# First attention's scores from stacked rounded halves instead of plain f32

**Trace summary.** The page is one execution under the profiler, slowest core; times in us unless marked ns, Lnnn a source line. Parts: engine busy times, 40 slices in busy tenths (PEclk is TensorE's granted clock), DMA queues, the critical chain, the costliest instruction groups (busy, mean ns, idle before and its releaser), DMA issues.

```text
span 2495.9 us, 28198 instructions
## 1 busy us (share of the span) xinstructions
PE 2433.6 (98%) x11057; PEld 1952.2 (78%) x11057; DVE 1708.5 (68%) x2247; ACT 991.9 (40%) x1332; POOL 164.0 (7%) x236
## 2 busy tenths in 40 slices
PE   7999899999999999999999999999999999999998
PEld 4876368888888888888778788888877787888887
DVE  7985687865658955668987785554699876733334
ACT  4244334522423522333855443122348554421221
POOL 0100240000000000000000000000001000000000
PEclk9999999999999999999999999999999999999999
DMA  8431003555552454553211235554532112223222
GB/s 331 174 115 59 17 30 119 191 182 202 177 208 82 161 182 164 173 174 125 91 62 56 79 107 163 175 185 150 178 120 78 53 47 85 101 78 117 87 89 86
DMA packets 67291, 315.42 MB, mean 126 GB/s; under 512 B 7223, under 2 KB 14775, under 8 KB 45144
## 3 DMA queue, kind: packets, MB, share of 16 engines
q1 hardware_dynamic: 41816, 221.34, 25.6%
q0 software_dynamic: 25344, 92.29, 11.5%
HBM read 311.50 MB, written 2.10 MB: 126 GB/s over the span
## 4 chain that ended last, share of the span: by engine, by line
PE 80%; DVE 11%; ACT 3%; issue 3%; DMA 2%; SPq 0%; POOL 0%; DVEq 0%; ACTq 0%
PE psum L780 22%; PE psum L782 22%; PE psum L781 22%; PE psum L1286 3%; PE psum L1011 2%; PE psum L1271 1%; DVE w_lo L2081 1%; DMA big<-in_ada_first 1%; PE psum L1067 1%; PE psum L1157 1%; PE psum L954 1%; DMA w_raw<-in_w 1%; PE psum L1342 1%; ACT w_hi L1468 1%; DVE cols L2404 1%
## 5 line engine op out<-in xcount | busy, mean ns | idle before, releaser
L2081 DVE TENSOR_TENSOR w_lo<-w_raw,w_hi 128x2048 fp32r<-128x2048 f32 (+1 forms) x192 | 419.0, 2183 | 320.7 <-ACT w_hi L1468 318.2
L780 PE MATMUL psum<-x_hi,w_hi 128*128 128x512 f32 x1568 | 617.0, 393 | 7.4 <-DVE w_lo L2081 5.3
L782 PE MATMUL psum<-x_hi,w_lo 128*128 128x512 f32 x1568 | 610.3, 389 | 0.0
L781 PE MATMUL psum<-x_lo,w_hi 128*128 128x512 f32 x1568 | 610.1, 389 | 0.0
L1468 ACT ACTIVATE w_hi<-w_raw 128x2048 fp32r<-128x2048 f32 (+1 forms) x192 | 350.5, 1825 | 490.2 <-DMA w_raw<-in_w 489.5
L781 PE MATMUL psum<-hidden_lo,w_hi 128*128 128x512 f32 (+1 forms) x971 | 375.4, 387 | 0.0
L780 PEld LDWEIGHTS psum<-x_hi,w_hi 128*128 128x128 f32 x1568 | 294.4, 188 | 73.4 <-DVE w_lo L2081 8.9
L780 PE MATMUL psum<-hidden_hi,w_hi 128*128 128x512 f32 (+1 forms) x907 | 351.2, 387 | 0.0
L782 PE MATMUL psum<-hidden_hi,w_lo 128*128 128x512 f32 (+1 forms) x907 | 350.5, 386 | 0.0
L781 PEld LDWEIGHTS psum<-x_lo,w_hi 128*128 128x128 f32 x1568 | 294.4, 188 | 63.6 <-issue 3.1
L782 PEld LDWEIGHTS psum<-x_hi,w_lo 128*128 128x128 f32 x1568 | 294.3, 188 | 61.3
(11 more groups left out here) (496 smaller groups left out, 3440.8 us busy)
## 6 DMA issues: line engine op xcount, KB each, us to landing
w_raw<-in_w SPq DMA_DIRECT2D x160, 1024.0 KB, 4.9
ada_w<-in_ada POOLq DMA_DIRECT2D x158, 512.0 KB, 3.9
w_raw<-in_w SPq DMA_DIRECT2D x32, 704.0 KB, 4.0
big<-in_ada POOLq DMA_DIRECT2D x18, 512.0 KB, 5.4
big<-in_ada_first SPq DMA_DIRECT2D x8, 1024.0 KB, 13.0
extra<-in_w_uq SPq DMA_DIRECT2D x8, 384.0 KB, 3.2
residual<-in_xT SPq DMA_DIRECT2D x2, 1024.0 KB, 6.8
cond_row<-in_c_row SPq DMA_DIRECT2D x4, 512.0 KB, 4.7
```

The source lines that it names most:

```text
L780: mm(o, w_h, x_h, start=first, stop=False)
L781: mm(o, w_h, x_l, start=False, stop=False)
L782: return mm(o, w_l, x_h, start=False, stop=last)
L2081: v.tensor_tensor(wl[:, r, 0:n], raw[:, r, 0:n], wh[:, r, 0:n].bitcast(f32), ALU.subtract).then_inc(w_split.sem, 1)
```

**Old kernel.**

- median of three runs: 2500.65 us (2497.95 to 2501.22)
- profiled execution, span: 2495.9 us
- TensorE busy: 2433.6 us, 98%
- VectorE busy: 1708.5 us, 68%
- ScalarE busy: 991.9 us, 40%
- GpSimd busy: 164.0 us, 7%
- first attention's scores run: from about 182 to 337 us of the span

**Task.**

```python
def _diff_attn(q, k, v, lam):
    s = jnp.einsum("bqhcd,bkhcd->bhcqk", q, k, preferred_element_type=jnp.float32) * (ATT_QK_DIM ** -0.5)
    p = jax.nn.softmax(s, axis=-1)
    w = p[:, :, 0] - lam * p[:, :, 1]
    return jnp.einsum("bhqk,bkhd->bqhd", w.astype(v.dtype), v)
```

**Change tried.** Query and key tiles of each component are stored again as f32r. For the component c of a head, `keys` holds the rounded high half in the component's own 64 rows and the low half in the other 64; `both` holds the rounded high half of the queries in both sets of rows; `low` holds the queries' low half in the component's rows and zeros in the others. The two matmuls then add high x high + high x low, and low x high. ScalarE writes the high halves (`split1`), VectorE the low halves and zeros (`low1`), for head 0 beside the v projection and for the others behind the blocks named in `SPLIT_BEHIND`. The key tiles take the room of the residual, which is therefore loaded a second time behind the last scores. The GpSimd padding is gone, `hidden2` has another place, and the causal mask's load shares the identity's semaphore.

```diff
--- before.py
+++ after.py
@@ -204,6 +204,7 @@
             return nc.alloc_sbuf_tensor_at(name, list(shape), dt, offset=where)
 
 
+        h_at = cursor[0]
         h = place("residual", [P, KD, T])
         first_at = cursor[0]
         first_home = place("first_rows", [P, CTX_ADA_N, ADA_COLS])
@@ -454,7 +455,14 @@
             pair = i // 8 + next_pair
             return (pair, now, late) if 0 < pair < HEADS2 // 2 else (pair, None, None)
         LRU_W = small[:, 0:4, :].rearrange("p a t -> p (a t)").rearrange("p (g n) -> p g n", g=16)
-        q_second = [big[:, 31, :], big[:, 30, :]] + [place("q_second%d" % hd, [P, T], at=xz_at + 4 * hd * T)[:] for hd in (2, 3)]
+
+        key_sets = [[rounded("keys%d%d" % (i, c), h_at + 4 * (3 * T * i + KEYS1 * c), KEYS1) for c in range(2)] for i in range(2)]
+        twice = [rounded("q_twice%d" % c, h_at + 4 * T * (6 + c)) for c in range(2)]
+        q_twice = [twice, [rounded("q_twice1%d" % c, big_tile(30 + c)) for c in range(2)],
+                   twice, [rounded("q_twice3%d" % c, xz_at + 4 * T * (2 + c)) for c in range(2)]]
+        low_homes = big_tile(28), big_tile(29), xz_at + 4 * T, big_tile(31)
+        q_low = [(rounded("q_low%d" % hd, big_tile(hd)), rounded("q_low1%d" % hd, low_homes[hd])) for hd in range(HEADS1)]
+        SPLIT_BEHIND = {0: (1, "q"), 1: (1, "k"), 4: (2, "q"), 5: (2, "k"), 8: (3, "q"), 9: (3, "k")}
         steps1 = [(hd, q) for hd in range(HEADS1) for q in range(T // P)]
 
         def rows1(n):
@@ -469,7 +477,7 @@
         u_cols, u_spec = ring_f[:, 0], (ring_f[:, 1], ring_f[:, 2])
         taps_diff = xz[:, 4:8, :]
 
-        hidden1, hidden2 = big[:, 27, 0:256], big[:, 31, 0:256]
+        hidden1, hidden2 = big[:, 27, 0:256], big[:, 27, 256:512]
         filter_w = staging
         k_spec = ([small[:, 6, :], small[:, 7, :], staging[:, 0, :], staging[:, 1, :]], [big[:, 27 + f, :] for f in range(4)])
 
@@ -567,7 +575,7 @@
             load(big[:, 30, :], a["v_bias"], "rope1_loaded")
             load_slot(mixed[1], 0)
             load(ident[:], a["ident"], "ident_loaded")
-            load(causal[:], a["causal"], "causal_loaded")
+            load(causal[:], a["causal"], "ident_loaded")
             load_stage(mixed[1], 1)
             load_stage(mixed[2])
             hy, out1 = mixed[3], mixed[4]
@@ -592,6 +600,10 @@
             load_slot(out1, 0)
             eng.wait_ge(S("fill_out").sem, fill_at["k", 1, 1, 1])
             load_slot(out1, 1)
+            eng.wait_ge(S("scores1").sem, 2 * len(steps1))
+            for half in range(2):
+                k4 = slice(4 * half, 4 * half + 4)
+                load(h[:, k4, :], a["xT"].rearrange("(k p) t -> p k t", p=P)[:, k4, :], "x_loaded%d" % half)
             eng.wait_ge(S("conv_out").sem, 4)
             load(cond_row[:], a["c_row"], "row_loaded")
             load_stage(out1, 2)
@@ -692,19 +704,6 @@
                 me.count(g.tensor_tensor(ur, ur, ss, ALU.subtract).then_inc(S("first_products").sem, 1), S("first_products"))
                 eng.wait_ge(*me.own())
 
-            def pad_queries(hd):
-
-                if hd < 2:
-                    eng.wait_ge(staging_used.sem, mixed[3].staged0 if hd else 1)
-                else:
-                    eng.wait_ge(slot_done.sem, mixed[4].slot0)
-                second = q_second[hd]
-                me.count(g.tensor_copy(second[64:128], big[64:128, hd, :]).then_inc(me.done.sem, 1), me.done)
-                me.count(g.memset(second[0:64], 0.0).then_inc(me.done.sem, 1), me.done)
-                eng.wait_ge(*me.own())
-                me.count(g.memset(big[64:128, hd, :], 0.0).then_inc(S("q_padded").sem, 1), S("q_padded"))
-                eng.wait_ge(*me.own())
-
             def load_columns(stages):
 
                 for st in stages:
@@ -715,8 +714,6 @@
                                 eng.wait_ge(x_ready.sem, KD)
                             if n in (ADA_PLACES - 1, EARLY_N):
                                 eng.wait_ge(S("row_made").sem, 1 if n < EARLY_N else 2)
-                            if n == 8:
-                                pad_queries(0)
                             if n == LATE_N + 2 * MODS_N:
                                 eng.wait_ge(S("values2").sem, HEADS2)
                             if n >= EARLY_N:
@@ -737,8 +734,6 @@
                 eng.wait_ge(*me.own())
 
             load_columns(mixed)
-            for hd in range(1, HEADS1):
-                pad_queries(hd)
             for part in range(2):
                 for f in range(2):
                     mirrored(part, f)
@@ -946,16 +941,18 @@
             def scores1(n, parts=(0, 1)):
                 hd, q = steps1[n]
                 if q == 0 and 0 in parts:
-                    eng.wait_ge(S("q_padded").sem, hd + 1)
+                    eng.wait_ge(S("split1").sem, 2 * hd + 2)
                 for c in parts:
 
                     eng.wait_ge(S("exp1").sem, max(0, 2 * (n - 1) + c + 1))
-                    queries = (q_second[hd] if c else big[:, hd, :])[:, q * P:(q + 1) * P]
-                    mm(ps[:, 2 * c, :], queries, KT1[:, hd, 0:T], start=True, stop=True)
-                    me.count(mm(ps[:, 2 * c + 1, 0:C], queries, KT1[:, hd, T:KEYS1],
-                                start=True, stop=True).then_inc(S("scores1").sem, 1), S("scores1"))
-
-            eng.wait_ge(L("ident_loaded").sem, L("ident_loaded").next(me))
+                    keys = key_sets[hd % 2][c]
+                    both, low = (x[hd][c][:, q * P:(q + 1) * P] for x in (q_twice, q_low))
+                    for dst, t in ((ps[:, 2 * c, :], slice(0, T)), (ps[:, 2 * c + 1, 0:C], slice(T, KEYS1))):
+                        mm(dst, both, keys[:, t], start=True, stop=False)
+                        ins = mm(dst, low, keys[:, t], start=False, stop=True)
+                    me.count(ins.then_inc(S("scores1").sem, 1), S("scores1"))
+
+            eng.wait_ge(L("ident_loaded").sem, L("ident_loaded").next(me, 2))
             def values1(hd):
                 eng.wait_ge(S("turned1").sem, 4 * hd + 4)
                 eng.wait_ge(S("head1").sem, hd)
@@ -1579,8 +1576,30 @@
             stage(mixed[1], lambda s, o, r, dst: act(
                 dst[:, 0:T if o < 2 else C], B(2 * r + o) if o < 2 else B(4 + 2 * r + o - 2, C), ident_f,
                 bias=V("mix_b_in", 4 + 2 * s + o % 2)))
-            stage(mixed[2], lambda s, o, r, dst: act(
-                dst[:, 0:256], ps[:, 2 * r + (0, 1, 4)[o // 2], (o % 2) * 256:(o % 2) * 256 + 256], ACT.Copy))
+
+            def split1(hd, what):
+
+                if hd == 0:
+                    eng.wait_ge(staging_used.sem, mixed[2].staged0)
+                if hd >= 2:
+                    eng.wait_ge(S("scores1").sem, 8 * (hd - 1))
+                if what == "q":
+                    for c in range(2):
+                        for half in range(2):
+                            ins = act(q_twice[hd][c][64 * half:64 * half + 64], big[64 * c:64 * c + 64, hd, :], ACT.Copy)
+                else:
+                    for c in range(2):
+                        rows = slice(64 * c, 64 * c + 64)
+                        ins = act(key_sets[hd % 2][c][rows], KT1[rows, hd, :], ACT.Copy)
+                ins.then_inc(S("halves1").sem, 1)
+
+            def v_out(s, o, r, dst):
+                return act(dst[:, 0:256], ps[:, 2 * r + (0, 1, 4)[o // 2], (o % 2) * 256:(o % 2) * 256 + 256], ACT.Copy)
+
+            evacuate(mixed[2], 0, v_out)
+            split1(0, "q")
+            split1(0, "k")
+            evacuate(mixed[2], 1, v_out)
 
 
             def hy_take(jj):
@@ -1700,6 +1719,8 @@
                     fill(use)
                 if hd and q == 1:
                     oroot1(hd - 1)
+                if n in SPLIT_BEHIND:
+                    split1(*SPLIT_BEHIND[n])
             eng.wait_ge(S("first_products").sem, 2)
             split_hi(mixed[4].slot0)
             osq1(HEADS1 - 1)
@@ -2390,11 +2411,35 @@
                     else:
                         staged(mixed[1], s, o, lambda x, q: used(v.tensor_copy(KT1[:, hd, T:KEYS1], x[:, 0:C]), q))
                 modulation(mixed[1], s)
+
+            def low1(hd, what):
+
+                eng.wait_ge(S("halves1").sem, 2 * hd + 1 + (what == "k"))
+                for c in range(2):
+                    rows, others = slice(64 * c, 64 * c + 64), slice(64 - 64 * c, 128 - 64 * c)
+                    if what == "q":
+                        ins = v.tensor_tensor(q_low[hd][c][rows], big[rows, hd, :], q_twice[hd][c][rows].bitcast(f32), ALU.subtract)
+                    else:
+                        keys = key_sets[hd % 2][c]
+                        ins = v.tensor_tensor(keys[others], KT1[rows, hd, :], keys[rows].bitcast(f32), ALU.subtract)
+                    done = S("split1") if c and what == "k" else me.done
+                    me.count(ins.then_inc(done.sem, 1), done)
+                eng.wait_ge(*me.own())
+                if what == "q":
+                    for c in range(2):
```

(16 more changed lines are left out.)

**Estimate beforehand.** The prediction took TensorE to bound most of the attention stage, with short waits on VectorE and ScalarE. Saving 11 us less 5 us for new rounding work gave 6 us less, 2494.5 us, range 2486 to 2503.

**After the run.** Run time went up by 1.0%.

The changed kernel takes 2526.27 us (median; 2525.14 to 2527.95) against 2500.93 us before (2497.95 to 2503.25), 25.3 us more: ratio 1.0104, 95% interval 1.0091 to 1.0116. The profiled executions span 2523.4 and 2495.9 us, 27.5 us apart.

The account below looks back on a forecast made before the run.

Parts of the forecast that it names:

- TensorE bounds the stage: Attention stage: bounded mostly by TensorE, in turns with short waits on VectorE and ScalarE; TensorE 96% busy before 215 us.
- one component's scores of a block get 0.59 us cheaper: Scores over 768 keys: 0.72 us instead of 1.31, 19 us less TensorE work over 32 parts.
- 11 us of it reach the end: Attention scores: 9 us saved on the chain from 215 to 340 us and about 2 us before it.
- head 0's rounding is hidden beside the first Hyena chunks: Before the first scores: head 0's copies and subtractions, about 4 us per engine, fall beside the first Hyena chunks.
- the later heads' 12 us on each engine fit mostly into waits: Attention stage: other three heads' 12 us each on ScalarE and VectorE, much of it in waits; 5 us charged.
- the wait for ScalarE at the block's end: Block's end, ahead of the next maxima: VectorE's low halves wait for ScalarE's; no separate size given.
- The case named for the slower side: Clock falls grow by two or three stretches, VectorE's 12 us wholly on the chain: 2506 us; slower given chance 0.14.
- The reload of the residual: Behind the last scores: the second load lands while the convolution ends, before it is read; no cost charged.

Follow-up runs that it names:

- VectorE's part alone: Changed kernel with all scores reading head 0's tiles; VectorE makes low halves of heads 1 to 3, ScalarE no high halves of them: 2509.19 us.
- ScalarE's alone: Changed kernel with all scores reading head 0's tiles; ScalarE makes high halves of heads 1 to 3, VectorE no low halves of them: 2505.62 us.

**Why the prediction was wrong.**

The forecast was 2494.5 us (2486 to 2503) and the time is 2526.3 us. The main cause of the slowdown is the new rounding work of heads 1 to 3, put into the engines' fixed orders ahead of the next block's maxima. With the rounding of these heads left out and the rounded matmuls kept the kernel took 2501.8 us against 2500.0 before: 23.6 of the 25.3 us are this work. It stands at six places and costs time in two ways, with TensorE running empty behind most of them (for up to 6.6 us) and its granted clock falling there:

- At three of the places VectorE had no idle time ahead of the maxima before the change, and its new work (1.9 to 2.7 us at each) passes on to all that follows. These three add 10.2 us; with VectorE's part alone they add 8.9 us, with ScalarE's alone nothing.
- At the other three VectorE had idled 3.5, 5.0 and 3.7 us there, but now waits 6.9, 7.1 and 6.3 us for ScalarE's rounded copies, at the end with finished scores in PSUM. These three add 14.6 us; with VectorE's part alone, free of that wait, they add nothing, and with ScalarE's alone 4.9 us.
- By the times of the whole kernel ScalarE's part alone costs 4 us, VectorE's alone 7.6 us, and the other 12 us appear only with both in sequence. No run took the waits alone away: with VectorE's part a block later the kernel took 2526.0 us, since TensorE then waited 17.4 us for the low halves of the keys.
- The fallen clock is part of it. With 95 idle matmuls in the gaps the kernel was 20.6 us over before instead of 25.3, so 4.8 us come back; how much more would come back with all gaps filled stays open.

Step by step:

- That TensorE bounds the stage and that one component's scores of a block get 0.59 us cheaper was right as a price: the trace shows 0.70 us in place of 1.31.
- That 11 us of it reach the end was at least twice too much. With the other heads' rounding left out the kernel had earned 5.0 us from block 0 to block 9, and kept 3.0 of them at the last block. What was lost went where the clock, already at 0.83 from 290 to 300 us before, was at 0.67; that the lower clock took it is read from this coincidence. With plain matmuls and all of the rounding the kernel took 2529.7 us, not clearly different from the change.
- That head 0's rounding is hidden beside the first Hyena chunks was wrong. VectorE was the late engine there: its first maxima began at 154.52 us instead of 150.47, TensorE ran dry for 3.35 us and then 1.91 us, and block 0 was 4.9 us late. With plain matmuls in the same place it was 3.0 us late; the other 1.9 us came with the leaner matmuls, behind whose gaps (0.7 us longer in sum) the clock fell, as it did not with the plain ones.
- That the later heads' 12 us on each engine fit mostly into waits, since VectorE is busy 79 of 125 us, and are worth 5 us, is the step that failed most: they cost 23.6 us. Idle time summed over a stretch is not room at one place. VectorE did idle ahead of its maxima, 29.3 us in 15 waits for scores, but not at three of the six places where the new work was put. The prediction named the wait for ScalarE at the block's end and gave it no duration, though in the kernel before ScalarE itself waited 5.07 us for TensorE just there, before its copy of the turned weights of block 4.
- The case named for the slower side, a falling clock and 12 us of VectorE on the chain, 2506 us, had two mechanisms that are there but too small: it left out that the two engines' parts come in sequence, about 12 us, and head 0's 4.9 us.
- The reload of the residual shows no cost: at the first addition that reads it (383.0 us before, 408.2 in the change) the kernel is 25.2 us late, as it was at the last block. Nor does the removal of GpSimd's padding: neither trace shows an engine waiting for GpSimd in this stretch.

**What to carry to other kernels.**

Work added to an engine that is idle a third of the time is free only if the idle time lies at its place in that engine's order: find the instruction that follows the new work, read how long the engine idled ahead of it, and ask who waits for it. Work split over two engines that must hand it over costs the first engine's own lateness as well, so add the longest wait of the producer at that place and not only the durations. When TensorE is kept going by small pieces that each pass through one PSUM bank, a delay of 5 us of another engine can empty it (6.6 us of nothing here), and a lower clock is paid on top.

**What the runs showed of the hardware.**

A gap of TensorE cost more than its length. In the changed kernel it issued nothing from 245 to 250 us and had 0.50 of the clock from 250 to 260 us. At 0.50, behind a further gap of 2.1 us, four 512-column passes took 3.26 us at 265 us, and 1.98 us at 272 us. Idle matmuls in the first of these gaps held the clock at 1.00 from 240 to 260 us; over all six gaps they returned 4.8 us, about a fifth of the loss. A gap of much the same length can cost the clock or not, by the work around it: behind gaps of 2.22 and 2.60 us between rounded score matmuls twelve passes took 5.29 us, behind gaps of 2.14 and 2.00 us between plain f32 ones 2.86 us. An operation on 64 rows costs VectorE as much as one on 128: 0.70 us for a subtraction of 64x512 (1.40 for two), against 0.69 us for an addition of two 128x512 tiles in the kernel before.
